# A hybrid decoder layer: four small routing transfers issued earlier, and softmax maxima written negated

### Which function is being tuned?

```python
h = hybrid_mixer(x, ...)          # x @ w_in; 4 gated-delta heads + 4 differential attention heads; @ w_out
x = layer_norm(DEEPNORM_ALPHA * x + h, ...)
h = mem_cross_attention(x, mem, ...)   # 4 heads of 256
x = layer_norm(DEEPNORM_ALPHA * x + h, ...)
h = moe_ffn(x, ...)               # router, top 4 of 32 experts, three 1024 x 1024 matrices each
x = layer_norm(DEEPNORM_ALPHA * x + h, ...)

# differential attention: s = q k^T * 64**-0.5, causal; softmax(s1) - lam * softmax(s2), times v
# cross attention:
s = jnp.einsum('bshd,bmhd->bhsm', q, k) * (XA_DH ** -0.5)
p = jax.nn.softmax(s, axis=-1)
o = jnp.einsum('bhsm,bmhd->bshd', p, v).reshape(B_, S_, D)
# routing:
logits = xt @ router_w + router_b
top_val, top_idx = lax.top_k(logits, TOP_K)
gate = jax.nn.softmax(top_val, axis=-1)
```

### Which lines change?

Three things. (1) The issues of the experts' down biases (2), the router's weights and the rank table move on ScalarE from behind the last cross-attention exponential to behind the issues of the gate and up biases, ahead of the copy of the first mixer transpose; the wait on the zeroed y buffer goes with them. The order among the four is kept. (2) The row maxima of both softmaxes are reduced with the negation in the reduction, straight into the bias of the exponential; the separate multiplication by the negative scale, a drain, and the buffer `stat_mx` go. (3) The scale, 1/8 or 1/16, is put in the copies of the scaled query units (dqk0, dqk1, xq0 to xq3) in place of the exponentials.

```diff
@@ ScalarE, differential attention
-            empty("dqk0", dqk3[:, 0:2, :], as3(2))
-            empty("dqk1", dqk3[:, 2:4, :], as3(2))
+            empty("dqk0", dqk3[:, 0:2, :], as3(2), scale=DIFF_SCALE)
+            empty("dqk1", dqk3[:, 2:4, :], as3(2), scale=DIFF_SCALE)
...
-                    act.activation(dp[h % 2][:, c, a:b], dp[h % 2][:, c, a:b], ACT.Exp, scale=DIFF_SCALE,
+                    act.activation(dp[h % 2][:, c, a:b], dp[h % 2][:, c, a:b], ACT.Exp,
@@ ScalarE, the transfers
             empty_vm(1)
             act.wait_ge(mix_ready, 2)
             for w, n in enumerate(["exp_b_gate", "exp_b_up"]):
                 act.dma_start(m1_mem[N_EXPERTS * w:N_EXPERTS * (w + 1), :], d[n][0]).then_inc(ld_bias, 16)
+            act.wait_ge(y_zero, 1)
+            for h in range(2):
+                act.dma_start(y_sb[64 * h:64 * h + N_EXPERTS, :], d["exp_b_down"][0][:, h * HALF:(h + 1) * HALF]).then_inc(ld_bdown, 16)
+            act.dma_start(router_w.rearrange("p (k e) -> p k e", k=KC),
+                          d["router_w"][0].rearrange("(k p) e -> p k e", p=P)).then_inc(ld_rt, 16)
+            act.dma_start(ranks, d["consts"][0:N_EXPERTS, K_RANK:K_END]).then_inc(ld_rank, 16)
             empty_T("mixT", 0, xT)
             empty_T("mixT", 2, xT)
...
             load_gains("ln2")
             cross_exp(3)
-            act.wait_ge(y_zero, 1)
-            for h in range(2):
-                act.dma_start(y_sb[64 * h:64 * h + N_EXPERTS, :], d["exp_b_down"][0][:, h * HALF:(h + 1) * HALF]).then_inc(ld_bdown, 16)
-            act.dma_start(router_w.rearrange("p (k e) -> p k e", k=KC),
-                          d["router_w"][0].rearrange("(k p) e -> p k e", p=P)).then_inc(ld_rt, 16)
-            act.dma_start(ranks, d["consts"][0:N_EXPERTS, K_RANK:K_END]).then_inc(ld_rank, 16)
             empty_vm(2)
@@ ScalarE, cross attention (xq1, xq2, xq3 as xq0)
-                    act.activation(xp[:, h, b, :], bank(f"xs{h}")[:, b * 256:(b + 1) * 256], ACT.Exp, scale=XA_SCALE,
+                    act.activation(xp[:, h, b, :], bank(f"xs{h}")[:, b * 256:(b + 1) * 256], ACT.Exp,
...
-            empty("xq0", dqk3[:, 0:2, :], as3(2))
+            empty("xq0", dqk3[:, 0:2, :], as3(2), scale=XA_SCALE)
@@ VectorE, shifted(h, c)
-                dve.reduce_max(stat_mx[:, s:s + 1], p[:, 0:P], AX_X)
-                dve.reduce_max(stat_mx[:, s + 1:s + 2], p[:, P:384], AX_X)
-                dve.drain()
-                ts(stat_nb[:, s:s + 2], stat_mx[:, s:s + 2], -DIFF_SCALE, None, ALU.mult).then_inc(sm_in, 1)
+                dve.tensor_reduce(stat_nb[:, s:s + 1], p[:, 0:P], AX_X, ALU.max, negate=True)
+                dve.tensor_reduce(stat_nb[:, s + 1:s + 2], p[:, P:384], AX_X, ALU.max, negate=True).then_inc(sm_in, 1)
@@ VectorE, cross scores
-                dve.reduce_max(stat_mx[:, 2 * h:2 * h + 2], ps, AX_X)
-                dve.drain()
-                ts(stat_nb[:, 2 * h:2 * h + 2], stat_mx[:, 2 * h:2 * h + 2], -XA_SCALE, None, ALU.mult).then_inc(xsm_in, 1)
+                dve.tensor_reduce(stat_nb[:, 2 * h:2 * h + 2], ps, AX_X, ALU.max, negate=True).then_inc(xsm_in, 1)
```

More of the change, by code:

```diff
@@ L311, in trunk_kernel @@
         rs16 = take(16)
-        stat_mx, stat_nb, stat_l, stat_r = take(8), take(8), take(8), take(8)
+        stat_nb, stat_l, stat_r = take(8), take(8), take(8)
         bn = take(12)
@@ L901, in empty_oT @@
                 empty(f"oT{h}", oT[:, 2 * h:2 * h + 2, :], as3(2))
-            empty("xq0", dqk3[:, 0:2, :], as3(2))
-            empty("xq1", dqk3[:, 2:4, :], as3(2))
+            empty("xq0", dqk3[:, 0:2, :], as3(2), scale=XA_SCALE)
+            empty("xq1", dqk3[:, 2:4, :], as3(2), scale=XA_SCALE)
             cross_exp(0)
-            empty("xq2", dqk3[:, 4:6, :], as3(2))
+            empty("xq2", dqk3[:, 4:6, :], as3(2), scale=XA_SCALE)
             cross_exp(1)
-            empty("xq3", dqk3[:, 6:8, :], as3(2))
+            empty("xq3", dqk3[:, 6:8, :], as3(2), scale=XA_SCALE)
             cross_exp(2)
```

### Where does the old version spend its time?

One profiled execution on the slowest core, in us unless ns is written; L12 is line 12 of the kernel. 1 busy time (PEld: TensorE's weight loads), 2 busy tenths in 40 slices (PEclk: granted clock), 3 DMA queues, 4 the chain that ended last, 5 costly groups with the idle time before them and its releaser, 6 DMA issues.

```text
span 1213.8 us, 19629 instructions
## 1 busy us (share of the span) xinstructions
PE 1058.9 (87%) x7607; PEld 488.7 (40%) x7608; DVE 315.2 (26%) x993; ACT 187.9 (15%) x434; POOL 24.3 (2%) x34
## 2 busy tenths in 40 slices
PE   9999999999879889989797979796969696978786
PEld 7776874964423333323232323232323232323232
DVE  1757433212412212222121212122112121212122
ACT  0221431120111111111010101111101010101012
POOL 0110010100000000000000000000000000000000
PEclk9999999999889999999898989898989898989898
DMA  9743240587799999999999999999999999999996
GB/s 349 278 165 139 71 173 9 209 339 328 302 430 431 427 432 430 433 431 433 431 432 432 432 431 432 432 427 437 424 438 431 431 432 431 431 430 431 431 425 281
DMA packets 34953, 446.40 MB, mean 368 GB/s; under 512 B 5920, under 2 KB 6384, under 8 KB 19184
## 3 DMA queue, kind: packets, MB, share of 16 engines
q1 hardware_dynamic: 31040, 442.30, 86.3%
q10 hardware_dynamic: 3888, 3.76, 0.9%
HBM read 445.00 MB, written 1.05 MB: 367 GB/s over the span
## 4 chain that ended last, share of the span: by engine, by line
PE 50%; DMA 41%; DVE 4%; issue 2%; DVEq 1%; ACTq 1%; ACT 1%; POOLq 0%; SPq 0%; POOL 0%; PEldq 0%
DMA main<-in_exp_w_down_dram 41%; PE bank L1585 12%; PE bank L1648 10%; PE bank L1021 5%; PE bank L1031 5%; PE bank L1415 2%; PE bank L1335 2%; PE bank L1487 2%; PE bank L1627 1%; PE bank L1104 1%; PE bank L1577 1%; ACTq L919 1%; DVEq L2166 1%; DVE kst L2172 1%; DVE main L2159 1%
## 5 line engine op out<-in xcount | busy, mean ns | idle before, releaser
L1585 PE MATMUL bank<-main 128*32 128x512 f32 x3008 | 360.7, 633 | 106.8 <-DMA main<-in_exp_w_up_dram 96.5
L1585 PEld LDWEIGHTS bank<-main 128*32 128x32 f32 x3008 | 112.6, 116 | 350.7 <-issue 345.4
L1648 PE MATMUL bank<-main,kst 128*32 128x512 f32 x1504 | 181.7, 598 | 30.9 <-DMA main<-in_exp_w_down_dram 18.9
L2159 DVE TENSOR_TENSOR main<-bank,main 128x256 f32<-128x256 f32 x94 | 39.6, 422 | 550.3 <-PE bank L1627 550.3
L1532 PE MATMUL bank<-main 64*128 64x512 f32 x384 | 95.6, 615 | 0.8 <-ACT main L969 0.8
L944 ACT ACTIVATE main<-bank 128x512 f32<-128x512 f32 x46 | 27.5, 598 | 418.5 <-PE bank L1585 418.1
L1648 PEld LDWEIGHTS bank<-main,kst 128*32 128x32 f32 x1504 | 40.4, 109 | 105.0 <-issue 79.2
L1031 PE MATMUL bank<-main 128*128 128x512 f32 x176 | 77.0, 593 | 0.0
L1021 PE MATMUL bank<-main 128*128 128x256 f32 x288 | 63.5, 380 | 0.0
L1021 PEld LDWEIGHTS bank<-main 128*128 128x128 f32 x288 | 54.3, 190 | 7.6 <-issue 0.3
L1487 PE MATMUL bank<-main,kst 128*32 128x256 f32 x752 | 53.0, 394 | 2.0 <-DVE kst L2063 2.0
(11 more groups left out here) (325 smaller groups left out, 768.0 us busy)
## 6 DMA issues: line engine op xcount, KB each, us to landing
main<-in_exp_w_up_dram SPq DMA_DIRECT2D x28, 4096.0 KB, 33.3
main<-in_exp_w_down_dram SPq DMA_DIRECT2D x28, 4096.0 KB, 38.6
main<-in_exp_w_gate_dram SPq DMA_DIRECT2D x36, 2048.0 KB, 26.0
main<-in_exp_w_gate_dram SPq DMA_DIRECT2D x14, 4096.0 KB, 40.8
main<-in_exp_w_up_dram SPq DMA_DIRECT2D x7, 2048.0 KB, 14.8
main<-in_exp_w_down_dram SPq DMA_DIRECT2D x7, 2048.0 KB, 13.8
main<-in_w_in_dram SPq DMA_DIRECT2D x5, 2048.0 KB, 22.9
main<-in_w_in_dram SPq DMA_DIRECT2D x8, 512.0 KB, 9.8
```

What stands on the lines that cost most here:

```text
L1585: last = pe.matmul(gu_bank[at:at + CAP, :], xg_chunk(k), hidden, start=(k == 0), stop=(k == KC - 1))
L1648: last = pe.matmul(y_bank[at:at + CAP, :], hT[:, j, f, :], row(role, j)[:, h * HALF:(h + 1) * HALF], start=(f == 0 and pair == 0), stop=(f ...
L2159: return tt(dst, gT[:, :, w, :, :], b.unsqueeze(3).broadcast_to([P, 4, 2, CAP]), ALU.add)
```

### How long did it take before?

| | |
|---|---|
| median of 3 runs | 1211.85 us |
| span of the profiled execution | 1213.8 us |
| TensorE busy | 1058.9 us (87%) |
| VectorE busy | 315.2 us (26%) |
| ScalarE busy | 187.9 us (15%) |
| moved by DMA | 446.40 MB, mean 368 GB/s |
| chain that ended last | PE 50%, DMA 41%, DVE 4% |

### Did it help?

About level: a run takes 0.18% more time than it did.

The changed kernel took 1214.14 us (median of 12 runs, 1211.95 to 1216.79), the kernel before 1211.84 us (12 runs, 1211.51 to 1213.92): a ratio of 1.0018, interval 1.0009 to 1.0026. It is slower, by 2.3 us in the medians. In a second series of 12 runs it took 1214.17 us (1211.75 to 1216.62) beside 1211.96 us of the kernel before (23 runs), ratio 1.0012, interval 1.0000 to 1.0025.

A forecast was written before the change was run, and what follows sets the result against it. The prediction took the expert-weight stream (431 GB/s from about 330 us) to set the end, its start set by TensorE's path through attention and routing. Terms -1.5 - 0.5 + 1.9 = -0.1 us gave 1211.7 us, 8 in 10 between 1209.5 and 1213.7 us.

The forecast's parts named there:

- That time won before the loop arrives whole at the end: Before the expert-weight stream, gapless from about 330 us: a microsecond TensorE loses or gains there should arrive whole at the end.
- The gain of 1.5 us from moving the four issues away from the full queue: Late cross attention, 250 to 276 us: TensorE no longer waits for ScalarE, held 11.59 us in an issue; -1.5 us.
- The gain of 0.5 us from the negated maxima: Differential attention: a drain and a small VectorE operation per score pair go, saving TensorE's whole 0.48 us idle; -0.5 us.
- The loss of 1.9 us at the projection: At 183 us: four more issues ahead of the first mixer copy make TensorE stand still 1.5 to 2.5 us; +1.9 us.
- The fear that the queue would fill there as at 253 us: At 183 us: full queue holds ScalarE some 5 us more ahead of the projection; slower by over 0.2% had chance 0.14.
- The 1216 us given for that case: Forecast total, about 1216 us, if the queue fills at 183 us and holds ScalarE some 5 us more.
- The sum on the path: The two gains and the loss before the loop together: -1.5 - 0.5 + 1.9 = -0.1 us.

### Why was the prediction wrong?

**The main cause.** The kernel is slower because four issues stand ahead of ScalarE's copy of the first mixer transpose, and TensorE stands still for 1.94 us ahead of the output projection. It costs twice. Its length is on the path, and with it fewer executions reach the lowest times: the executions of one kernel lie in bands about 2 us apart, and the higher bands go with stretches at half clock. With the two copies put ahead of the same issues the kernel took 1210.17 us in place of 1214.14 us; with the stop alone, made by idle copies in the kernel before and no transfer moved, it took 1215.30 us beside 1211.84 us; with the stop filled by products that nobody needs, and the projection starting at the same moment, 1212.19 us beside 1214.17 us of the changed kernel in the same series.

**The forecast** was 1211.7 us, 1209.5 to 1213.7 us, and 0.70 for no change within 0.2%. Measured was 1214.14 us: outside the range, the ratio 1.0018 (1.0009 to 1.0026) just inside 0.2% and clearly above 1.

**That time won before the loop arrives whole at the end: right.** In the two profiles of the changed kernel the first load of the loop is issued at 319.17 and 316.95 us, 2.2 us apart, and the times are 1214.08 and 1211.75 us, 2.3 us apart.

**The gain of 1.5 us from moving the four issues away from the full queue: right in its cause, 0.3 us too large.** The forecast took the whole idle time between 250 and 276 us, 1.49 us, for the gain; it fell to 0.30 us, by 1.19 us. The same last issue took 0.60 us at the new place and 11.59 us at the old one.

**The gain of 0.5 us from the negated maxima: too large.** TensorE's idle time in differential attention fell by 0.3 us (0.48 to 0.19 us). Here too the forecast took the whole idle time for the gain. Alone, this part gave 1211.61 us beside 1212.02 us, not to be told from no change.

**The loss of 1.9 us at the projection: right as a length.** It was 1.94 us. The fear that the queue would fill there as at 253 us did not come true: the last issue took 0.60 us. The 1216 us given for that case should by its own terms have been 1216.7 us (1211.7 + 5).

**The sum on the path: 0.5 us off.** 1.94 - 1.19 - 0.3 is 0.45 us; two executions of the lowest band, before and changed, differ by 0.46 us at the first load of the loop, and the lowest times of the two kernels by 0.4 and 0.2 us in the two series (1211.95 and 1211.51 us, 1211.75 and 1211.53 us). The forecast had -0.1 us.

**The step that failed** is that the stop was priced by its length alone. "TensorE, full until then, stands still for 1.5 to 2.5 us: +1.9 us" took the clock for given, as the trace of the kernel before had a granted clock of 1.00 around 183 us. But that same trace had the sign: its routing, at 306 to 320 us, ran at a granted clock of 0.76, and a second execution of the same program ran it at 1.00. This stretch lies on the path. From the issue of the last loads ahead of the routing to the first load of the loop, five traces in the lowest band of their kernels take 43.0 us, with a clock of 1.00 in the routing; the other five take 45.2 us (clock 0.76) or 47.6 us (0.55 to 0.60).

How often an execution pays this went with whether TensorE stood still at 183 us. Counting executions within 1 us of the lowest of their own series: 14 of 47 where it did (the changed kernel twice, the transfers moved alone, the delay alone), 102 of 152 where it did not (the kernel before, the softmax part alone, the copies ahead of the issues, and the stop filled with 8 or 16 products). The share is lower with the stop in each of the four series (25 against 83%, 27 against 66%, 42 against 63%, 25 against 69%), though series of the kernel before itself range from 6 of 12 to 10 of 12. If executions are independent of each other, chance alone gives such a difference far more rarely than once in 1000. The median of the changed kernel lies in the second band, that of the kernel before in the first; this is the rest of the 2.3 us. Over all runs the means are 1214.17 us (24 runs of the changed kernel) and 1212.77 us (105 runs of the kernel before), 1.4 us apart.

The Trainium skill, on the page "TensorE: Matmul & The Clock Gate", section "What's actually happening", says that the array's clock has a full and a half level, set by how busy the engine has lately been, and that the monitor runs free of the kernel's start, so that one program meets it differently from run to run. The traces agree on the levels: in the trace with the transfers moved alone the granted clock was 0.50 from 310 to 318 us and 1.00 from 190 to 306 us. That an unchanged program took 1211.46 and 1217.83 us fits the rest, but the monitor itself is in no trace here.

**What stays open.** The half clock was seen at the stop in one of the four profiles with a stop (granted 0.76 at 183 to 190 us, transfers moved alone); in the other three it was 1.00 there. The half clock in the routing came in three of these four, and also in two of the six without a stop (the kernel before and the copies ahead of the issues), so the stop is not needed for it. Why a stop at 183 us should make it more frequent at 306 us, 120 us of dense work later, no run shows. How the extra bands share between the two places isn't known either, as only one execution of each series has a trace. Nor is the routing all that makes bands: in its first profile the kernel before was 2.2 us late already at 50 us, behind a wait of 1.18 us for the input. That the stop is what matters, and not the transfers, rests on counts (10 of 12 within 1 us of the lowest with the stop filled against 3 of 12 without, and 5 of 12 with the delay alone), not on a mechanism.

### What carries over to other kernels?

Transfers issued by a compute engine are work of that engine: here 0.45 us each. Put them behind the copy that the next product waits for, not ahead of it; moving two copies ahead of four issues was worth 4 us in the median (2.2 us in the lowest times, 1209.78 and 1211.95 us), where moving the issues away from the full queue had been worth 1.2 us. A stop of TensorE ahead of thin stages should be priced with what it may do to the clock, and times that come in bands be compared by the foot of the bands and by how many executions reach it.

### What did the runs show of the hardware that was not expected?

- The same program, on one core, took times in bands 2 us apart (1211.5, 1213.9, 1216.3 us), and bands could be read from the traces: between the same two issues around the routing it was 43.0 us with the routing at full clock, 45.2 us with a granted clock of 0.76 between 306 and 320 us, and 47.6 us with 0.55 to 0.60.
- Around a stop of 1.94 us, the only one in 67 us of TensorE's work, the granted clock was down to 0.76 over 7 us in one trace; in three other traces with a stop of 1.94 to 1.97 us it stayed at 1.00.
- Products made only to keep TensorE busy paid for themselves: 1.8 us of them in the gap went with a median of 1212.19 in place of 1214.17 us, with no change on the path (lowest time 1211.75 us in both).
- An added product of 128x128 float32 took 0.22 us, twice what had been reckoned for it; each stands twice in the records (16 for 8).
- The issue of the same small transfer took 11.59 us behind two broadcasts under a full load of the DMA engines (busy share 1.01), and 0.60 us behind small transfers at a quiet time (0.16).
